# A two-layer encoder trunk: scan inputs in step pairs, sine arguments built ahead of the scan, attention maps joined before the transposition

**Trace summary.** How to read it: one execution, slowest core, us unless ns; L and a number is a source line. 1 busy time by engine, 2 the same in 40 slices (tenths; PEclk the granted TensorE clock), 3 DMA queues, 4 the chain that set the end, 5 groups by cost and what they waited for, 6 DMA issues and landing times.

```text
span 1437.0 us, 19125 instructions
## 1 busy us (share of the span) xinstructions
PE 1348.0 (94%) x7246; PEld 980.9 (68%) x7246; DVE 875.8 (61%) x1138; ACT 694.7 (48%) x1023; POOL 135.4 (9%) x111
## 2 busy tenths in 40 slices
PE   6996889999899779899999999999999999999996
PEld 6865558888787555776766667676766666666663
DVE  6888754454398875666565665555665555665552
ACT  4568443434246863445454544454444444444442
POOL 0455200000006640000000000000000000000000
PEclk9997999999899889899999999999999999999999
DMA  8541325443643126699999999999999999999993
GB/s 347 173 171 34 126 106 215 177 175 124 265 125 117 63 66 236 258 411 390 410 421 421 421 421 419 410 421 422 420 422 421 408 420 421 421 421 420 421 421 164
DMA packets 66329, 435.58 MB, mean 303 GB/s; under 512 B 8192, under 2 KB 14720, under 8 KB 16576
## 3 DMA queue, kind: packets, MB, share of 16 engines
q1 hardware_dynamic: 64848, 429.60, 74.4%
q0 software_dynamic: 1392, 4.78, 1.0%
HBM read 429.11 MB, written 2.10 MB: 300 GB/s over the span
## 4 chain that ended last, share of the span: by engine, by line
PE 73%; DMA 9%; DVE 9%; ACT 5%; SPq 2%; issue 2%; ACTq 0%; DVEq 0%
PE ps L2208 19%; PE ps L2243 11%; PE ps L2194 9%; PE ps L2096 7%; PE ps L1863 6%; PE ps L2225 6%; PE ps L2075 4%; DMA raw<-wmoe 4%; DMA first_ring<-wmoe 4%; PE ps L2001 2%; PE ps L1978 2%; SPq L548 2%; DVE raw L1321 1%; PE ps L1901 1%; PE ps L1989 1%
## 5 line engine op out<-in xcount | busy, mean ns | idle before, releaser
L2096 PE MATMUL ps<-wsplit,xh 128*128 128x512 f32 (+1 forms) x352 | 111.4, 388 | 5.0 <-DVE hv L1388 3.4
L1398 DVE TENSOR_TENSOR low_raw<-raw,last_uppers 128x2048 fp32r<-128x2048 f32 x39 | 89.2, 2289 | 38.5 <-ACT last_uppers L839 38.5
L1398 DVE TENSOR_TENSOR low_first<-first_ring,first_uppers 128x2048 fp32r<-128x2048 f32 x31 | 70.8, 2291 | 37.8 <-ACT first_uppers L839 37.8
L2243 PE MATMUL ps<-raw,hn 128*64 128x256 f32 x784 | 92.4, 382 | 0.0
L1863 PE MATMUL ps<-hT,mixw 128*128 128x256 f32 x384 | 89.4, 394 | 3.1 <-DMA mixw<-wmix 2.2
L1398 DVE TENSOR_TENSOR low_raw<-raw,first_uppers 128x2048 fp32r<-128x2048 f32 x31 | 70.8, 2289 | 32.6 <-ACT first_uppers L839 32.6
L1668 DVE TENSOR_TENSOR hv<-hv,ps 128x256 f32<-128x256 f32 x56 | 23.6, 421 | 105.3 <-ACT hv L989 105.3
L1362 DVE TENSOR_TENSOR wsplit<-raw,wsplit 128x2048 fp32r<-128x2048 f32 x33 | 74.5, 2289 | 20.1 <-ACT wsplit L798 20.1
L1863 PEld LDWEIGHTS ps<-hT,mixw 128*128 128x128 f32 x384 | 75.0, 198 | 15.2 <-issue 2.5
L2243 PE MATMUL ps<-last_ring,hn 128*64 128x256 f32 x704 | 83.2, 382 | 0.0
L989 ACT ACTIVATE hv<-ps 128x256 f32<-128x256 f32 x56 | 21.5, 384 | 127.5 <-PE ps L2208 127.5
(11 more groups left out here) (352 smaller groups left out, 3013.0 us busy)
## 6 DMA issues: line engine op xcount, KB each, us to landing
raw<-wmoe SPq DMA_DIRECT2D x148, 1024.0 KB, 22.4
first_ring<-wmoe SPq DMA_DIRECT2D x95, 1024.0 KB, 23.4
last_ring<-wmoe SPq DMA_DIRECT2D x91, 1024.0 KB, 23.2
raw<-wdense SPq DMA_DIRECT2D x33, 1024.0 KB, 5.0
mixw<-wmix SPq DMA_DIRECT2D x12, 2048.0 KB, 8.3
cyt<-bmat SPq DMA_DIRECT2D x2, 2048.0 KB, 12.1
cw<-cmat SPq DMA_DIRECT2D x2, 2048.0 KB, 18.4
qk<-wglu SPq DMA_DIRECT2D x2, 1024.0 KB, 5.0
```

Source lines behind the costliest of these rows:

```text
L1398: tt(lows[at], ring[at], uppers[k % UPPERS].bitcast(F32), ALU.subtract).then_inc(s["lo_done"], 1)
L2096: ins = mm(to, x2[:, fx, t * P:(t + 1) * P], of, start=(fx == 0 and i == 0), stop=(fx == KT - 1 and i == 2))
L2243: ins = mm(to, xlight[:, m % 2, fx], of[:, :, q * P:(q + 1) * P], start=(fx == 0), stop=(fx == KT - 1), tile_position=(0, LCAP * q))
```

**Old kernel.**

- timed runs, median: 1440.24 us
- timed runs, lowest to highest: 1438.28 to 1445.99 us
- profiled execution, span: 1437.0 us
- busy share of the span: TensorE (PE): 94%
- VectorE (DVE): 61%
- ScalarE (ACT): 48%
- GpSimd (POOL): 9%
- GpSimd busy: 135.4 us, nearly all in the two mixers' scans

**Reference program.**

```python
lam_bar = jnp.exp(lam * step)
b_bar = ((lam_bar - 1.0) / lam)[:, :, None] * b
bu = jnp.einsum('blgh,gph->blgp', u_c, b_bar)
_, states = lax.associative_scan(_scan_combine, (a, bu), reverse=reverse, axis=1)
y = u * d + jnp.real(jnp.einsum('blgp,ghp->blgh', states, c))   # both directions
y = jax.nn.gelu(y);  y = y * jax.nn.sigmoid(y @ w_glu + b_glu);  y = rmsnorm(y, g_out)
# attention, per head
attn = jax.nn.softmax(s1, axis=-1) - lam * jax.nn.softmax(s2, axis=-1)
o = rmsnorm(jnp.einsum('bhqk,bkhe->bqhe', attn, vh), g_subln) * (1.0 - lambda_init)
# mixer out
x = x + jnp.concatenate([y_ssm, y_att], axis=-1) @ w_out
```

**Change tried.**

- The angles of all 16 steps are made ahead of the loop, in four parts of 4, 4, 3 and 5 steps, in tiles that are idle then: ScalarE makes the products and rounds them, GpSimd takes the fraction with two operations per part. The part around the two input evictions is interleaved with them. VectorE takes no fractions any more.
- In the loop ScalarE makes the three sine tables from the one fraction; the cosine is made from its absolute value, with a bias of a quarter turn, so the second set of angles is gone.
- The scan inputs of two steps are issued together, alternating between the two row halves of TensorE, into three PSUM banks instead of two.
- The attention maps are scaled in place by ScalarE, added by GpSimd, and transposed by TensorE (4 transpositions of 128x128 per head, in place of 8 products).
- ScalarE takes the scan's output out of PSUM (a copy and a square), and GELU runs on VectorE from these with one operation fewer; the outputs use one PSUM bank instead of two.
- Two scalings of 2-column operands on VectorE are tensor-tensor products now instead of tensor-scalar ones.

```diff
+TURN_STEPS = (4, 4, 3, 5)
...
+        turn_parts = (v[:].rearrange("p t n -> p (t n)"), hn[:, 0], hn[:, 1, 0:3 * SEQ],
+                      late[:].rearrange("p i t -> p (i t)"))
+        whole_parts = [qk[:].rearrange("p a h t -> p (a h t)")[:, at:at + n * SEQ] for at, n in ((0, 4), (4 * SEQ, 4), (0, 3), (3 * SEQ, 5))]
...
+        def scan_bank(n):
+
+            return n % 3
+
+        y_sum = ps[:, 3, 0:SEQ]
...
+                for b in range(len(TURN_STEPS)):
+                    pool.wait_ge(s["phase_ready"], len(TURN_STEPS) * l + b + 1)
+                    nc.gpsimd.tensor_scalar(whole_parts[b], whole_parts[b], ROUND, None, ALU.subtract).then_inc(s["whole_ready"], 1)
+                    pool.wait_ge(s["whole_ready"], len(TURN_STEPS) * l + b + 1)
+                    nc.gpsimd.tensor_tensor(turn_parts[b], whole_parts[b], turn_parts[b],
+                                            ALU.subtract).then_inc(s["frac_ready"], 1)
...
+                    for h in range(HEADS):
+                        if i == HEAD_AT[h] + T_DIAG:
+                            pool.wait_ge(s["map_scaled"], HEADS * l + h + 1)
+                            nc.gpsimd.tensor_tensor(S[:, h % 2, 0], S[:, h % 2, 0], S[:, h % 2, 1],
+                                                    ALU.add).then_inc(s["maps_joined"], 1)
...
-
+            phases_done = {}
+
+            def phases(l, b):
+
+                if b == 0:
+                    act.wait_ge(s["small_dve"], 2 * l + 2)
+                first = sum(TURN_STEPS[:b])
+                for i in range(first, first + TURN_STEPS[b]):
+                    for d in range(2):
+                        ins = nc.scalar.activation(turns_of(i)[:, d * NCH:(d + 1) * NCH], cst[:, C_T:C_T + NCH], ACT.Copy,
+                                                   scale=small[:, 4, 2 * i + d:2 * i + d + 1])
+                chain[0] += 1
+                phases_done[b] = chain[0]
+                ins.then_inc(s["act_chain"], 1)
+
+            def nearest(l, b):
+
+                act.wait_ge(s["act_chain"], phases_done[b])
+                if b >= 2:
+                    act.wait_ge(s["frac_ready"], len(TURN_STEPS) * l + b - 1)
+                nc.scalar.activation(whole_parts[b], turn_parts[b], ACT.Copy, bias=ROUND).then_inc(s["phase_ready"], 1)
+
+            def trigs(l, i):
                 n = GP * l + i
-                act.wait_ge(s["small_dve"], 2 * l + 2)
-                if n:
-                    act.wait_ge(s["frac_ready"], n)
-                for d in range(2):
-                    turn = small[:, 4, 2 * i + d:2 * i + d + 1]
-                    c = slice(d * NCH, (d + 1) * NCH)
-                    nc.scalar.activation(phase[:, 0, c], cst[:, C_T:C_T + NCH], ACT.Copy, scale=turn)
-                    ins = nc.scalar.activation(phase[:, 1, c], cst[:, C_T:C_T + NCH], ACT.Identity, bias=col[:, 17:18],
-                                               scale=turn)
-                chain[0] += 1
-                ins.then_inc(s["act_chain"], 1)
-
-            def nearest(l, i):
-                act.wait_ge(s["act_chain"], chain[0])
-                if GP * l + i >= 2:
-                    act.wait_ge(s["trig_ready"], GP * l + i - 1)
-                nc.scalar.activation(turns[:, i % 2], phase[:], ACT.Copy, bias=ROUND).then_inc(s["phase_ready"], 1)
-
-            def trigs(l, i, between=None):
-                n = GP * l + i
-                act.wait_ge(s["frac_ready"], n + 1)
+                act.wait_ge(s["frac_ready"], len(TURN_STEPS) * l + turn_part(i) + 1)
                 if n >= 3:
                     act.wait_ge(s["products"], n - 2)
-                nc.scalar.activation(trig[:, n % 3, 0], turns[:, i % 2, 1], ACT.Sin, scale=-TWOPI)
-                if between:
-                    between()
-                nc.scalar.activation(trig[:, n % 3, 1], turns[:, i % 2, 0], ACT.Sin, scale=-TWOPI)
-                nc.scalar.activation(trig[:, n % 3, 2], turns[:, i % 2, 0], ACT.Sin,
-                                     scale=TWOPI).then_inc(s["trig_ready"], 1)
+                chain[0] += 1
+                nc.scalar.activation(trig[:, n % 3, 0], turns_of(i), ACT.Abs).then_inc(s["act_chain"], 1)
+                nc.scalar.activation(trig[:, n % 3, 1], turns_of(i), ACT.Sin, scale=-TWOPI)
+                nc.scalar.activation(trig[:, n % 3, 2], turns_of(i), ACT.Sin, scale=TWOPI)
+                act.wait_ge(s["act_chain"], chain[0])
+                nc.scalar.activation(trig[:, n % 3, 0], trig[:, n % 3, 0], ACT.Sin, bias=col[:, 16:17],
+                                     scale=-TWOPI).then_inc(s["trig_ready"], 1)
+
+            def take_y(l, ft):
+
+                act.wait_ge(s["c_done"], GP * l + 4 * (ft + 1))
+                nc.scalar.activation(yt[:, ft], y_sum, ACT.Copy)
+                nc.scalar.activation(th[:, ft], y_sum, ACT.Square).then_inc(s["y_taken"], 1)
 
...
                         full(unit(l, f"turn{h - 2}"))
+                    else:
+                        act.wait_ge(s["trig_ready"], GP * l + sum(TURN_STEPS[:h + 2]))
                     for m in range(2):
                         act.wait_ge(s["score_ready"], 2 * (HEADS * l + h) + m + 1)
                         pb = ps[:, bank(unit(l, f"map{h}.{m}"))]
...
                     act.wait_ge(s["sums_ready"], HEADS * l + h + 1)
-                    if h:
-                        full(unit(l, f"turn{h - 1}"))
                     for m in range(2):
                         for q in range(TT):
                             c = 80 + 4 * (h % 2) + 2 * m + q
-                            ins = nc.scalar.activation(diag[:, m, q], ident, ACT.Copy, scale=col[:, c:c + 1])
-                    ins.then_inc(s["diag_ready"], 1)
+                            ins = nc.scalar.activation(S[:, h % 2, m, q], S[:, h % 2, m, q], ACT.Copy, scale=col[:, c:c + 1])
+                    ins.then_inc(s["map_scaled"], 1)
                 elif at == T_TURN:
                     u = unit(l, f"turn{h}")
...
                 if l == 0:
                     act.wait_ge(s["in_cst"], 16)
                 phases(l, 0)
+                phases(l, 1)
                 nearest(l, 0)
                 for k in range(2):
+                    if k:
+                        phases(l, 2)
+                        nearest(l, 1)
+                        phases(l, 3)
                     u = unit(l, "zu", k)
                     full(u)
                     nc.scalar.activation(uT[:, 2 * k:2 * k + 2, :], ps[:, bank(u)].rearrange("p (a t) -> p a t", a=2),
                                          ACT.Copy).then_inc(s["emptied_act"], 1)
+                nearest(l, 2)
+                nearest(l, 3)
                 for k in range(PAIRS):
                     u = unit(l, "bt", k)
                     full(u)
                     nc.scalar.activation(bw[:, k], ps[:, bank(u)].rearrange("p (r d m) -> p r d m", r=2, d=2),
                                          ACT.Copy).then_inc(s["emptied_act"], 1)
-                phases(l, 1)
-                trigs(l, 0, lambda: nearest(l, 1))
+                trigs(l, 0)
                 for i in range(STEPS):
-                    if i + 2 < GP:
-                        phases(l, i + 2)
-                        trigs(l, i + 1, lambda: nearest(l, i + 2))
-                    elif i + 1 < GP:
+                    if i + 1 < GP:
                         trigs(l, i + 1)
+                    if i == 1:
+                        act.wait_ge(s["frac_ready"], len(TURN_STEPS) * (l + 1))
                     for k in range(6):
                         if ZQKV_AT[k] != i - 1:
...
                         else:
+                            act.wait_ge(s["trig_ready"], GP * l + TURN_STEPS[0])
                             nc.scalar.activation(v[:, k - 4], pb, ACT.Copy).then_inc(s["emptied_act"], 1)
...
+                    if i % 4 == 1 and 1 < i < GP + 2:
+                        take_y(l, i // 4 - 1)
                     for at in (T_EXP, T_DIAG, T_TURN, T_OUT):
...
+                dve.wait_ge(s["y_taken"], FT * l + ft + 1)
+                link(stt(th[:, ft], th[:, ft], 0.044715, yt[:, ft], ALU.mult, ALU.mult))
+                tt(th[:, ft], th[:, ft], yt[:, ft], ALU.add).then_inc(s["gin"], 1)
+
+            def gelu_out(l, ft):
+
+                dve.wait_ge(s["gtanh"], FT * l + ft + 1)
+                stt(th[:, ft], th[:, ft], 1.0, yt[:, ft], ALU.add, ALU.mult).then_inc(s["g_ready"], 1)
+
+            def rotate_in(l, i):
 
                 n = GP * l + i
-                dve.wait_ge(s["phase_ready"], n + 1)
-                stt(turns[:, i % 2], turns[:, i % 2], ROUND, phase[:], ALU.subtract,
-                        ALU.subtract).then_inc(s["frac_ready"], 1)
-
-            def gelu_in(l, ft):
-
-                dve.wait_ge(s["c_done"], GP * l + 4 * (ft + 1))
-                y = ps[:, 2 + ft % 2, 0:SEQ]
-                link(nc.vector.tensor_copy(yt[:, ft], y))
-                link(tt(th[:, ft], yt[:, ft], y, ALU.mult))
```

(120 more changed lines are left out.)

**Effect.**

| | before | after |
|---|---|---|
| timed runs, median | 1439.26 us | 1491.1 us |
| lowest to highest | 1437.15 to 1445.99 us | 1479.45 to 1494.72 us |
| profiled execution, span | 1437.0 us | 1488.3 us |

A forecast was written before the change was run, and what follows sets the result against it. It took TensorE to bound the scans early and a VectorE, ScalarE, VectorE chain late. Per layer 12 plus 5 minus 5 gave 12 us, 24 for two, taken as 22 off 1440: 1418 us, between 1402 and 1434.

The forecast's parts named there:

- The front's term: Ahead of each layer's scan: bw emptied at about 37 instead of 31.26, TensorE waiting for it, a cost of 5 us a layer.
- GpSimd's operations, put at 22 us: In the front: two GpSimd passes over 4096 columns, about 22 us in all, 11 of them for the first two parts.
- The join should hide: Late scan: GpSimd's adding up of a head's maps, 1.4 us per head, was to cost no time.
- the late pace: Scan with the heads running: two steps, about 14 us before, were expected to take about 11.
- The 12 us a layer: Late scan: the gain from VectorE's and ScalarE's dropped work over four pairs of steps, 12 us a layer.
- such a chain: Late scan: VectorE, ScalarE, VectorE in sequence set the pace, with VectorE busy for 14.06 of 15 us.
- The gain on TensorE: Early scan: scan inputs, 16.6 us a layer in records, 5 us less with the two row halves side by side.
- its strongest other way: Front fully exposed at 10 us a layer, join delaying transpositions so the late pace stays: about 1455 us; slower had 0.09.

**Why the prediction was wrong.**

It forecast 1418 us, faster by 22, and the kernel took 1491.1 us, 52 more than the kernel before.

- **The main cause is the front, the stretch ahead of each layer's scan steps: GpSimd and VectorE hold each other up, and everything behind waits.** The change gives GpSimd eight operations there (two per part, 2.4 to 5.5 us each) beside VectorE's six products on the output matrices. These read two SBUF tiles each. They took 2.29 us before and 2.8 to 5.0 us in the changed kernel, so TensorE's local products, which need the output matrices, began at 56.28 us instead of 43.96. GpSimd's eight operations alone, added to the kernel before with nothing in the front waiting for them, cost 41 us; the changed kernel with these fractions on VectorE took 1454.84 us, 36 less. The Trainium skill, "SBUF — State Buffer", section "Who interferes with whom", states that a VectorE instruction with two SBUF inputs contends with a GpSimd instruction that reads SBUF, as its second input comes over a shared port; by that, these products would stretch and those on PSUM would not. The trace agrees: the scan's VectorE addition of a PSUM and an SBUF operand took 0.70 us before and after, with GpSimd at work beside it. GpSimd is held up as well: its 128x512 operations in the scan of the kernel before took 1.27 us, and 1.63 and 1.71 where a VectorE fraction, which reads two SBUF tiles, ran beside them.
- **A third of the front's loss is TensorE's clock.** The local products ended 18.9 us later in the first layer. TensorE had stood idle for 5.12 and 4.20 us ahead of them, and the granted clock in them was 0.50, the lower of its two levels (1.2 of 2.4 GHz): 13.92 us instead of 7.36. With the fractions on VectorE the clock was 1.00 and they took 7.36 us. The prediction had no term for it.
- **The front's term was priced for the wrong wait.** It put 5 us a layer on the late emptying of bw, the transposed input matrices. That emptying came at 38.81 us, close to the 37 forecast, but with bw emptied first (from 33.83 us) the kernel still took 1489.03 us. The front cost 18.9 us in the first layer. GpSimd's operations, put at 22 us, took 27.9; what they do to VectorE had no term.
- **"The join should hide" was the step that failed late.** The prediction saw the late pace of 14 us for two steps fall to 11, since VectorE and ScalarE lose work. The work did go: VectorE's fractions are no longer there. But the pace was 14.6 us, set by a loop that the change closed: GpSimd turns back two steps and joins (adds up) a head's two maps, TensorE transposes the result and does the next scores, and only then issues the outputs that free GpSimd's buffers. In the first layer the stretch from the last v projection to the GLU products took 7.5 us longer than before. With the outputs issued ahead of the transpositions, all work the same, the kernel took 1473.02 us, 18 less; with the fractions on VectorE, this order took 1454.84 down to 1439.64.
- **The 12 us a layer were not there to be had in full.** With both losses undone the kernel took 1439.64 us beside 1441.7 before, no difference that was measured. From the end of the last v projection to the GLU products it took 59.1 us instead of 61.3 in the first layer and 59.2 instead of 62.0 in the second: 2.2 and 2.8 us less, where 12 were forecast. Two late steps still took 12.9 to 13.5 us on VectorE, where they had taken 13.9 to 14.8: work on the scores, table load, exponentials, scaling, table load, sines and the next step stand in one chain over VectorE and ScalarE. The prediction had named such a chain, and then subtracted the engines' busy time from its pace. Behind the first layer's GLU products 4.4 us went at a lower TensorE clock than before.
- **The gain on TensorE was real.** The scan inputs' records fell from 16.6 to 10.2 us. With the front undone, the stretch from the end of the local products to the end of the last v projection took 45.1 us (52.65 to 97.73) instead of 48.7 (51.32 to 100.05): 3.6 us a layer, where 5 were forecast.
- **Both losses stood in the prediction as its strongest other way, at too small a price.** It had the front exposed with 10 us a layer and the late pace kept by the join, at about 1455 us (these terms with the 5 us on TensorE add up to 1450). The late outputs did stay at 14 to 15 us, and 16.9 in the last pass. The front cost nearly twice the 10 us, through the contention and the clock, which this way did not have.

**What to carry to other kernels.**

Before giving GpSimd work because it is idle, look at what VectorE does in the same stretch: beside products that read two SBUF tiles each, the work here was paid for twice, on GpSimd and by VectorE, and again by TensorE behind them. Where a helper engine is put between two stages of another engine's queue, follow the buffers round: if what frees the helper is queued behind what waits for it, there is a loop, and an order can be worth more than an operation (15 to 18 us here). Take a gain from the chain that sets a pace, not from the busy time of its engines.

**What was not expected of the hardware.**

Turning a tensor-scalar operation on a 128x2 tile into a tensor-tensor one, VectorE's scaling of two columns, lowered its mean from 652 to 394 ns in the first layer, but the new form is not shown to be the reason. Three of the eight fell beside a GpSimd operation and took 0.59 to 1.05 us; the five that began while GpSimd stood idle took 0.16 us. All eight of the old form had run beside GpSimd, in 0.51 to 1.07 us. The new form reads two SBUF tiles as well, so it waits for GpSimd too. What the old form of this scaling takes with GpSimd idle, no run shows.
